# Banded attention: the product of the exponentials and the reciprocal of their sum moves from VectorE to GpSimd

**Profiler page.** How to read it: one execution, slowest core, us unless ns; L and a number is a source line. 1 busy time by engine, 2 the same in 40 slices (tenths; PEclk the granted TensorE clock), 3 DMA queues, 4 the chain that set the end, 5 groups by cost and what they waited for, 6 DMA issues and landing times.

```text
span 1240.7 us, 17360 instructions
## 1 busy us (share of the span) xinstructions
PE 1198.3 (97%) x6764; PEld 991.3 (80%) x6764; DVE 878.0 (71%) x1494; ACT 709.9 (57%) x1177; POOL 197.8 (16%) x234
## 2 busy tenths in 40 slices
PE   6999999998999999998899999999989999999998
PEld 5887778776888888866688888887879877888887
DVE  6588757875788778785578777887796367756554
ACT  6556564655766656566566666577652345644542
POOL 2084307350000000342110000020054000000000
PEclk9999999999999999999999999999999999999999
DMA  7744435331464455533247555463322234565551
GB/s 272 267 170 136 137 127 180 134 136 44 166 236 174 181 185 184 205 135 120 81 155 270 204 204 198 142 207 130 136 83 88 69 126 146 184 207 186 180 194 68
DMA packets 28577, 199.92 MB, mean 161 GB/s; under 512 B 3201, under 2 KB 3217, under 8 KB 5201
## 3 DMA queue, kind: packets, MB, share of 16 engines
q1 hardware_dynamic: 27504, 194.03, 44.8%
q0 software_dynamic: 848, 4.49, 1.0%
q10 hardware_dynamic: 144, 0.30, 0.1%
HBM read 196.19 MB, written 2.62 MB: 160 GB/s over the span
## 4 chain that ended last, share of the span: by engine, by line
PE 83%; DVE 8%; ACT 4%; POOL 2%; issue 2%; DMA 1%; POOLq 0%; SPq 0%; DVEq 0%; ACTq 0%
PE ps L2087 24%; PE ps L2120 20%; PE ps L2249 17%; PE ps L2253 9%; PE ps L2330 2%; PE ps L2105 2%; DVE wl L1614 2%; POOL small L1192 2%; PE ps L2194 1%; PE ps L2178 1%; PE ps L2153 1%; PE ps L2140 1%; ACT wh L1347 1%; DVE arena L1711 1%; DVE arena L1699 1%
## 5 line engine op out<-in xcount | busy, mean ns | idle before, releaser
L1614 DVE TENSOR_TENSOR wl<-raw,wh 128x1024 fp32r<-128x1024 f32 (+1 forms) x366 | 439.9, 1230 | 47.3 <-ACT wh L1347 47.2
L1347 ACT ACTIVATE wh<-raw 128x1024 fp32r<-128x1024 f32 (+1 forms) x366 | 373.3, 1049 | 104.5 <-PE ps L2087 62.3
L2087 PE MATMUL ps<-wh,XX 128*128 128x512 f32 (+1 forms) x1056 | 281.9, 400 | 1.5 <-ACT XX L1363 0.8
L2249 PE MATMUL ps<-XX,wh 128*128 128x512 f32 x960 | 239.9, 392 | 0.0
L2087 PEld LDWEIGHTS ps<-wh,XX 128*128 128x128 f32 x1056 | 188.8, 189 | 40.2 <-issue 4.6
L1192 POOL TENSOR_TENSOR small<-small,keep 128x16 f32<-128x16 f32 (+2 forms) x36 | 84.5, 2348 | 775.4 <-DVE small L1627 449.5
L2249 PEld LDWEIGHTS ps<-XX,wh 128*128 128x128 f32 x960 | 174.1, 189 | 32.2
L2087 PE MATMUL ps<-wl,XX 128*128 128x512 f32 (+1 forms) x528 | 141.6, 390 | 1.7 <-DVE wl L1614 1.6
L2253 PEld LDWEIGHTS ps<-XX,wl 128*128 128x128 f32 x960 | 130.7, 190 | 11.3 <-DVE wl L1614 2.1
L2253 PE MATMUL ps<-XX,wl 128*128 128x256 f32 x960 | 134.2, 283 | 1.2 <-DVE wl L1614 1.2
L2120 PE MATMUL ps<-wh,HH 128*128 128x512 f32 x392 | 123.8, 397 | 0.3 <-ACT HH L1419 0.3
(11 more groups left out here) (223 smaller groups left out, 1247.6 us busy)
## 6 DMA issues: line engine op xcount, KB each, us to landing
raw<-in_w SPq DMA_DIRECT2D x181, 1024.0 KB, 5.0
scr<-arena POOLq DMA_DIRECT2D x1, 1536.0 KB, 8.3
raw<-in_w SPq DMA_DIRECT2D x2, 528.0 KB, 3.7
x<-in_xr SPq DMA_DIRECT2D x2, 512.0 KB, 6.4
x<-in_x SPq DMA_DIRECT2D x2, 512.0 KB, 8.3
arena<-scr POOLq DMA_DIRECT2D x1, 1024.0 KB, 7.2
out<-x SPq DMA_DIRECT2D x4, 256.0 KB, 2.0
arena<-in_c POOLq DMA_DIRECT2D x1, 908.0 KB, 6.1
```

The costliest lines, as they stand in the source:

```text
L1347: s.activation(K.wh[n % RING][:, o], K.raw[n % RAW][:, o], ACT.Copy).then_inc(S["hi"], 1)
L1614: v.tensor_tensor(K.wl[n % RING][:, o], K.raw[n % RAW][:, o], K.wh[n % RING][:, o].bitcast(F32), ALU.subtract).then_inc(S["lo"], 1)
L2087: e = pe.matmul(o, xa[:, 4 * si + j, t], wt[:, j, :], start=i == 0 and si == 0, stop=i == 11 and si == 1, skip_group_check=True)
L2249: e = pe.matmul(K.bank[b], h[:, k, cols], K.XX[:, k], start=k == 0, stop=False, skip_group_check=True)
```

**Timings so far.**

| what | value |
|---|---|
| median of three runs | 1245.92 us |
| profiled execution | 1242.9 us, span 1240.7 us |
| PE busy | 1198.3 us (97%) |
| DVE busy | 878.0 us (71%) |
| ACT busy | 709.9 us (57%) |
| POOL busy | 197.8 us (16%), none from 845 to 885 us |
| chain that ended last | PE 83%, DVE 8%, ACT 4%, POOL 2% |
| PE, DVE, ACT busy, 845 to 855 us | 8.22, 9.68, 7.24 of 10 us |
| the same, 855 to 865 us | 9.34, 8.41, 9.68 of 10 us |
| the same, 865 to 875 us | 8.12, 5.43, 7.92 of 10 us |
| the same, 875 to 885 us | 10.00, 8.18, 7.20 of 10 us |

**Computes.**

```
# per head, 2 blocks of 128 queries; row block 0 sees 128 keys, block 1 sees 256
s   = q @ k.T * 64 ** -0.5 + bias          # masked outside the window
s   = concat([s, sink])                    # 129 and 257 columns
p   = exp(s - s.max(-1))
den = p.sum(-1)
p   = p / den                              # the step that the change moves
o   = p[..., :-1] @ v
```

**Patch.** For the attention with the sink, VectorE makes the reciprocal of both sums and signals a new semaphore, `dv`. GpSimd waits for it, multiplies the two parts of the tile by their reciprocals in place, and signals `rd`, for which TensorE's transposes wait as before. VectorE's wait for its own reciprocal is gone there. The other two attentions are as they were.

```diff
-    a.S = {s: sem(f"swa_{s}") for s in ("sc", "mk", "ex", "pa", "rd", "oh", "on")}
+    a.S = {s: sem(f"swa_{s}") for s in ("sc", "mk", "ex", "dv", "pa", "rd", "oh", "on")}
...
# gpsimd_program
+    def weigh(a, k):
+
+        if a.sink:
+            sp, p, c = a.spans(k), a.Pb[k % 3], 2 * (k % 4)
+            W.wait_ge(a.S["dv"], k + 1)
+            for i in range(a.parts):
+                o = p[:, sp[i]:sp[i + 1]]
+                t = g.tensor_scalar(o, o, a.st[:, 16 + c + i:17 + c + i], None, ALU.mult)
+            t.then_inc(a.S["rd"], 1)
+
...
# vector program, weigh
         W.wait_ge(a.S["ex"], k + 1)
+        if a.sink:
+            v.reciprocal(rd, den).then_inc(a.S["dv"], 1)
+            return
         v.reciprocal(rd, den).then_inc(S["v_own"], 1)
         W.wait_ge(S["v_own"], own.up())
         for i in range(a.parts):
```

More of the change, by code:

```diff
@@ L973, in mixer_views @@
     a.spans = lambda k: [0, 384] if ng == 3 else [0, 128, 384]
-    a.S = {s: sem(f"{name}_{s}") for s in ("v", "sq", "early", "sum", "rs", "qn", "rot", "mul", "rope", "qkT", "tab", "sc", "mk", "ex", "pa", "rd", "oh", "on")}
+    a.S = {s: sem(f"{name}_{s}") for s in ("v", "sq", "early", "sum", "rs", "qn", "rot", "mul", "rope", "qkT", "tab", "sc", "mk", "ex", "dv", "pa", "rd", "oh", "on")}
     a.S["table"] = K.S["t" + name]
@@ L1319, in on_sum @@
         power(c.rsn[:, 4 * tt:4 * tt + 4], 4).then_inc(c.S["op"], 1)
-    share = dict(root=root, residues=residues, mixer_load=mixer_load, qk_sum=qk_sum, qk_rope=qk_rope, third_tables=third_tables, bias_load=bias_load, bias_rows=bias_rows,
+    share = dict(root=root, weigh=weigh, residues=residues, mixer_load=mixer_load, qk_sum=qk_sum, qk_rope=qk_rope, third_tables=third_tables, bias_load=bias_load, bias_rows=bias_rows,
                  bias_lines=bias_lines, bias_back=bias_back, sc2=sc2, bq_sum=bq_sum, z_out=z_out, dn_rows=dn_rows, dn_aq=dn_aq, dn_at=dn_at,
```

**Predicted.** TensorE bounds the kernel, but around the last attention latency to the transposes counts: 4 x 0.55 = 2.2 us lost, less up to 0.5 us, leaves about 1.7 us, so 1247.6 us, range 1244.8 to 1250.8 us.

**After the run.** Change in run time: +0.53%.

The changed kernel takes 1252.57 us (median of 5 runs, 1249.48 to 1252.82). The ratio to the kernel before is 1.0053, with an interval of 1.0042 to 1.0065: it is slower, by 6.7 us in the medians. The time before, 1245.92 us, is a median of five runs too. The forecast was 1247.6 us with a range of 1244.8 to 1250.8 us.

What follows compares the result with a forecast made beforehand.

Steps and rivals of the forecast that it cites:

- the path from reciprocal to transposes grows by about 0.55 us per head: Last attention: GpSimd's products, about 1.0 us per head plus signal, replace VectorE's 0.55 us; heads 1, 3, 5, 7 lose 2.2 us.
- the 0.1 us for the signal: Last attention, per head: the signal between engines was to add about 0.1 us to GpSimd's products.
- Contention: GpSimd and VectorE at work together could stretch the products; it widened the range upwards, with no size given.
- The heads that the prediction gave slack, 2, 4 and 6: Last attention: these heads have around 1 us of slack in front of their transposes and hide the longer path.
- The credit for the freed VectorE: Ahead of head 1, VectorE's backlog shrinks by head 0's product, bringing back up to 0.5 us; later freed time buys little.
- The way to the other side: VectorE's backlog behind the attention starts earlier, outweighing the longer path: near 1243.5 us; chance of over 0.2% faster 0.07.

**Why the prediction was wrong.**

The direction and the mechanism were right; the size was not. The forecast was a loss of 1.7 us, from 1245.9 to 1247.6 us, and the kernel lost 6.7 us.

**The main cause.** GpSimd's two products of a head take 1.5 us, and at two heads 2.4 us, where VectorE took 0.55 us, and the odd heads stand in TensorE's way with that. With GpSimd multiplying at heads 0, 2, 4 and 6 alone the kernel took 1244.19 us, ratio 1.0004 (0.9994 to 1.0015); at heads 1, 3, 5 and 7 alone, 1250.94 us, ratio 1.0059 (1.0041 to 1.0078), the whole loss. With every signal of the change in place but one column multiplied per instruction, it took 1244.25 us, ratio 1.0006 (0.9994 to 1.0018). So the length of the products brings most of the loss; what signals, new order and freed VectorE add up to is 2.2 us at most.

**The step that the path from reciprocal to transposes grows by about 0.55 us per head was mis-sized.** It came from 0.4 us for 129 columns and 0.6 us for 257, taken from a 128x512 product of 1.04 us on GpSimd. They measured 0.61 and 0.93 us undisturbed, 1.5 us in place of 1.0 us for the pair; the 0.1 us for the signal was right. From the start of the reciprocal to the transposes it was 0.80 us for a head that TensorE waits for, and is 1.82 us: 1.02 us more, nearly twice the forecast. One shape and one operation were used as a price for another; the 128x128 product of 0.49 us that the prediction had beside it, scaled by its columns, would have given 0.98 us for 257.

**Contention was named as something that widens the range, but had no price in the sum.** At heads 3 and 4 the 129-column product takes 1.5 us in place of 0.6 us. It starts 0.17 us after a weight instruction of VectorE, and ends 0.5 us after that one does. When VectorE was made to wait for these two products first, they took 0.62 us like the others, and the kernel took 1250.32 us. The change itself made this meeting: the weight instruction used to be queued behind VectorE's own product. At head 3 the path thus grew by 1.92 us, from 0.80 to 2.72 us. The Trainium skill, in "SBUF — State Buffer", section "SBUF: two separate sides", says that a VectorE instruction with two inputs in SBUF and a GpSimd instruction that reads SBUF exclude each other for the length of the instruction; the weight instruction has two. The traces agree where the weight instruction starts first: the product ends 0.5 us after it, and with one column the delay is the same 0.9 us.

**TensorE's clock was missing from the sum.** Behind the wait of 2.57 us for head 3 the granted clock fell to 0.50, 1.2 GHz. The next three groups of TensorE took 0.77, 1.66 and 1.79 us, where the kernel before took 0.55, 0.93 and 1.21 us for the same instructions: 1.5 us. It fell once more behind a wait of 2.53 us that ended at 913.9 us, and the three groups behind that took 1.11, 1.91 and 1.83 us in place of 0.66, 1.06 and 1.63 us: near 1.4 us, which is all that the part behind the attention lost. That second fall does not come from the products' length. The kernel before has the same wait of 2.54 us there without a fall in its profile, and the kernel with one column per product has it with a fall and the same 1.4 us, though its attention is only 0.5 us longer than before. Whether the change makes this fall more frequent stays open: all six profiles with GpSimd at the odd heads have it, the two others do not. When the wait for head 3 was filled with matmuls the clock stayed at 1.00 there, but the filling overran the wait and the total did not change, so the worth of the clock alone is read from durations and not shown by a time.

**The clock differs between executions of one kernel, the kernel before too.** In 30 further executions of the kernel before, the mean clock went from 1.000 (seven, 1242.2 to 1242.5 us) to 0.996 (eleven, 1245.5 to 1246.5 us). In ten of the change it was 0.993 to 0.997, never as high as 0.999. Where it was 0.997, the kernel before took 1244.8 to 1245.1 us (five executions) and the change 1249.5 and 1249.9 us. So by estimate 4.4 to 5.1 us of the loss stand at the same mean clock, and the rest of the 6.7 us goes with a lower one. Taking both falls out of the pair of profiles leaves 3.8 us, still over twice the forecast.

**The heads that the prediction gave slack, 2, 4 and 6, were told rightly, but for one.** Heads 2 and 6 have no wait in the trace of the changed kernel. Head 4, whose product was slowed to 2.4 us, has one of 0.32 us, and head 0, which was left out of the sum, one of 0.84 us that the later wait of head 1 takes in.

**The credit for the freed VectorE was about right.** The product of head 0 no longer done there, and the backlog ahead of head 1, gave back 0.6 us (the path of head 1 grew by 1.02 us, its transposes came 0.42 us later), where up to 0.5 us was forecast. The 4.2 us taken off VectorE as a whole bought no more than that and perhaps 0.4 us at head 7, a gain whose origin was not traced.

The delay adds up, measured from head 0's reciprocal to each head's transposes: head 1 +0.42 us, head 3 +2.40 us, head 5 +5.10 us, head 7 +5.75 us. Steps: 0.42; 1.98 (path 1.92); 2.70 (path 1.03, clock 1.54); 0.65 (path 1.01, less 0.36 regained). The forecast had 0.55 us for each of these four heads, 2.2 us, less 0.5 us.

**The way to the other side** (VectorE's backlog starts earlier and the kernel gains) did not come about. Even with one column per product, where the path was as long as before but for head 3 (1.74 us in place of 0.80 us, the contention), the kernel was not faster than before, ratio 1.0006 (0.9994 to 1.0018). The freed time brought head 1's transposes 0.55 us forward there, and no gain that the whole time shows.

**What to carry to other kernels.**

Before an operation moves to an idle engine, look at who waits for its result: if TensorE waits, the move is a matter of latency, and the other engine's price must be taken for that operation, size and kind. Look also at what the first engine will start in the time that it gains, since this runs beside the moved operation and may block it. If only every second item stands on the path, move only the others: here the even heads alone went over at a cost of 1.9 us at most, and with no gain. And look at the clock in several executions before one profile is compared with another: here two falls, one of them at a place that the change did not touch, made 2.9 of the 6.7 us between the profiles.

**What the runs showed of the hardware.**

- A product of a tile and a scalar per partition takes on GpSimd 0.28 us for 1 column (0.54 us for a pair), 0.61 us for 129 and 0.93 us for 257: the last two differ by 0.32 us for 128 columns, 2.5 ns each. VectorE's 290 and 349 ns differ by 59 ns for the same 128 columns, 0.46 ns each. The Trainium skill, in "GPSIMD Engine Reference", section "4.1 Engine selection", calls operations with one input roughly line-rate on GpSimd; these runs do not bear that out for a product of one tile and one scalar per partition.
- The delay shows in one order only. The weight instruction of VectorE that starts first delays GpSimd's product by 0.9 us. The ones that start at 850.13 and 877.31 us in the changed kernel, while the 257-column products of heads 0 and 7 are still at work until 850.45 and 877.59 us, are recorded at 1.22 us, as long as without a neighbour. And the taps of the convolution, which VectorE ran beside the pairs of heads 0, 1, 2 and 7, did not lengthen these: 1.52 to 1.55 us.
- Waits of about the same length left TensorE's clock now at full and now at half speed: behind 2.54 us in the kernel before at 1.00, behind the same 2.54 us in the kernel with one column per product at half (1.11 us in place of 0.66 us for the same four matmuls), behind 2.57 us in the changed one at 0.50, and behind the wait of 2.2 us for head 7 at 0.61 in the mean of 878 to 880 us in one execution of the change and at 1.00 in another.
